# A second group of x in its own buffer, woven into the first group's key blocks

### What does this kernel compute?

```python
mod = (c @ w_mod[l] + b_mod[l])[:, None, :]
shift, scale, gate = jnp.split(mod.astype(jnp.float32), 3, axis=-1)
h = (_standardize(x) * (1.0 + scale) + shift).astype(dt)
proj = h @ w_in[l]
(q_a, k_a, v_a, z_a, q_b, f_b, i_b, z_b, pre_c, post_c, u_c, z_c, g_a, g_b, g_c) = jnp.split(proj, splits, axis=-1)
o_a = _stick_breaking(q_a, k_a, v_a)      # each in heads
...
merged = (sigmoid(g_a) * (y_a @ w_branch[l, 0]) + sigmoid(g_b) * (y_b @ w_branch[l, 1])
          + sigmoid(g_c) * (y_c @ w_branch[l, 2]))
y = merged @ w_out[l]
x = _standardize(alpha * x + (1.0 + gate) * y) * ln_g[l] + ln_b[l]
```

### Which lines change?

- The second group of x (chunk 1) has a buffer of its own, `x1`, in room that is used later for the low and high parts of the fourth chunk; w_mod has eight buffers, in room that the third chunk's parts use later.
- TensorE turns the column tiles of both chunks in one order, `TURNS`, and takes two of the second chunk's key blocks into the loop of the first; these two use the banks `st_ps`.
- The sums of the modulation are taken one tile ahead; the second group's statistics, normalisation and low parts lie between the first group's tiles.
- In the first three chunks ScalarE writes the modulated tile back to PSUM and copies its high part from there, and VectorE takes the low part by one subtraction; GpSimd's pass (`add_shift`) is left to the last two chunks.
- The first four weight splits' low parts are all VectorE's.
- The stores of the first ten key blocks are issued right behind their own eviction; later ones, as before, behind the next.
- The third, fourth and fifth chunks have their statistics, roots, normalisation and turns placed anew.

```diff
+TOGETHER = 2
+FIRST_KEYS = 6
+TURNS = [(0, 0), (0, 1), (0, 2), (0, 3), (1, 0), (1, 1), (0, 4), (1, 2), (0, 5), (1, 3), (0, 6), (1, 4), (0, 7), (1, 5), (1, 6), (1, 7)]
+N_FIRST = len(TURNS)
+TURNS += [(c, k) for c in range(TOGETHER, NC) for k in range(KD)]
+LATE = 2
+MODULATE_AT = {4: 2, 11: 3, 13: 4}
+STATISTICS_AT = {0: 2, 9: 3}
+INVERT_AT = {1: 2, 9: 3}
+NORMALISE_AT = {2: 2, 9: 3}
+IN_PSUM = 3
+STORE_NOW = FIRST_KEYS + 4
...
-        wm = [ev[0][:].rearrange("p a b -> p (a b)"), ev[1][:].rearrange("p a b -> p (a b)"),
-              left[:].rearrange("p a b -> p (a b)")[:, 0:KD * P]]
+        wm = [wm_all[:, j, :] for j in range(8)]
...
             for m in range(MOD):
                 load_mod(m)
                 if m == 1:
                     load_piece(0)
-                if m == 2:
                     load_piece(1)
+                if m == 3:
+                    load_x(1)
                 if m == 7:
                     load_piece(2)
                     load_piece(3)
...
+            for i, (c, k) in enumerate(TURNS[:N_FIRST]):
+                if i in (0, 1):
+                    turn_x(*TURNS[i + 2])
+                if i == 3:
+                    turn_x(*TURNS[4])
+                if 3 <= i < N_FIRST - 2:
+                    turn_x(*TURNS[i + 2])
+                for n in (range(WB) if c == 0 else range(WB, FIRST_KEYS)):
+                    product(n, k)
...
+                if c < IN_PSUM:
+                    nc.scalar.activation(turn_bank(m)[:], turn_bank(m)[:], ACT.Identity, scale=mod[:, 1, k:k + 1],
+                                         bias=mod[:, 0, k:k + 1]).then_inc(y_done, 1)
+                    act.wait_ge(y_done, m + 1)
+                    nc.scalar.activation(h(0, c, k), turn_bank(m)[:], ACT.Copy).then_inc(h_hi_done, 1)
...
                 take(n)
-                if n > 2:
+                if n < STORE_NOW:
+                    store(n)
+                elif n > STORE_NOW:
                     store(n - 1)
...
+            for c, k in TURNS[:N_FIRST]:
+                if c == 0 and 0 < k < 4:
+                    modulation(k)
+                if c == 0 and 4 <= k < KD - 1:
                     modulation(k + 1)
-                low_part(0, k)
-                if k == 2:
+                if (c, k) == (1, 1):
+                    modulation(4)
+                low_part(c, k)
+                if (c, k) == (0, 0):
+                    split(1)
+                if (c, k) == (0, 1):
+                    statistics(1)
+                    invert(1)
+                if (c, k) == (1, 0):
                     split(2)
+                    split(3)
...
+                if c < IN_PSUM:
+                    nc.vector.tensor_tensor(h(1, c, k), turn_bank(m)[:], h(0, c, k).bitcast(F32), ALU.subtract).then_inc(h_lo_done, 1)
+                    return
```

More of the change, by code:

```diff
@@ L114 @@
 TURN_IN = {WB * c + (WB - 2 if c == LAST_PRE else WB - 1): c + 1 for c in range(1, NC - 1)}
-MODULATE_AT = {n - (2 if c == NC - 1 else 1): c for n, c in TURN_IN.items()}
+TOGETHER = 2
[4 more added lines that the diff above has]
+LATE = 2
+TURN_AT = {(n + (k + LATE) // KD, (k + LATE) % KD): (c, k) for n, c in TURN_IN.items() if c < NC - 1 for k in range(KD)}
+TURN_AT |= {(n, k): (c, k) for n, c in TURN_IN.items() if c == NC - 1 for k in range(KD)}
+MODULATE_AT = {4: 2, 11: 3, 13: 4}
[3 more added lines that the diff above has]
+IN_PSUM = 3
+N_IN_PSUM = IN_PSUM * KD
+STORE_NOW = FIRST_KEYS + 4
 N_KEYS = sum(p[0] == "k" for p in PRODUCTS)
@@ L148, in prefix @@
         MOD = 2 * KD
-        hp_hi = sb("hp_hi", [P, KD, PRE_T], F32R)
-        hp_lo = sb("hp_lo", [P, KD, PRE_T], F32R)
+        LAST_AT, LAST_W = CHUNKS[LAST_PRE]
+        hp = [[sb(f"hp{c}_{part}", [P, KD, 512], F32R) for part in ("hi", "lo")] for c in range(TOGETHER)]
+        with nc.sbuf_tensor("a_wm", [P, 8, D], F32) as wm_all:
+            pass
+        hp.append([sb(f"hp{TOGETHER}_{part}", [P, KD, 512], F32R) for part in ("hi", "lo")])
         ho_hi, ho_lo = g["ho_hi"], g["ho_lo"]
+        with nc.sbuf_tensor("a_x1", [P, 4, D], F32) as x1:
+            pass
+        hl_hi, hl_lo = sb("hl_hi", [P, KD, LAST_W], F32R), sb("hl_lo", [P, KD, LAST_W], F32R)
+        hp.append([hl_hi, hl_lo])
         arena = sb("arena", [P, 4 * D])
@@ L178, in prefix @@
         c_loaded, scale_bias = s_("c_loaded"), s_("scale_bias")
-        wm_loaded, wm_used = [s_(f"wm_loaded{i}") for i in range(3)], s_("wm_used")
+        wm_loaded, wm_used = [s_(f"wm_loaded{i}") for i in range(len(wm))], s_("wm_used")
+        rest_loaded, y_done = s_("rest_loaded"), s_("y_done")
         mod_ready = s_("mod_ready")
@@ L182, in prefix @@
         gate_ready, diag_done, gate_rows, gate_done = s_("gate_ready"), s_("diag_done"), s_("gate_rows"), s_("gate_done")
-        x_loaded, w_loaded = [s_(f"x_loaded{i}") for i in range(4)], [s_(f"w_loaded{i}") for i in range(2)]
+        x_loaded, w_loaded = [s_(f"x_loaded{i}") for i in range(8)], [s_(f"w_loaded{i}") for i in range(2)]
         w_hi_done, w_lo_done = s_("w_hi_done"), [s_(f"w_lo_done{i}") for i in range(2)]
@@ L203, in by_act @@
         def by_act(c):
-            return group(c)[::2] if c else group(c)
+            return group(c)[::2] if c >= TOGETHER else group(c)[0:4 - c]
         def key_cols(n):
@@ L210, in key_cols, with x_tile, x_slot, bank @@
             return slice(at, at + width)
+        def x_tile(t):
+            return (x1 if t // 4 == 1 else xt)[:, t % 4, :]
+        def x_slot(t):
+            return t % 4 + 4 * (t // 4 == 1)
         def turn_bank(m):
-            return (tp + st_ps)[m % 4]
+            return tp[m % 2] if m < N_FIRST + KD else (tp + st_ps)[m % 4]
+        def bank(n):
+            return (acc + st_ps)[n] if n < FIRST_KEYS else acc[(n - FIRST_KEYS) % NACC]
+        def bank_before(n):
+            return n - FIRST_KEYS if n < FIRST_KEYS + NACC else n - NACC
         def h(part, c, k):
@@ L241, in load_x @@
             def load_x(c):
-                after(sp, turned, KD * c)
+                if c >= TOGETHER:
+                    sp.wait_ge(turned, TURNS.index((0 if c == TOGETHER else c - 1, KD - 1)) + 1)
                 for t in group(c):
-                    sp.dma_start(xt[:, t % 4, :], x[t * P:(t + 1) * P, :]).then_inc(x_loaded[t % 4], 16)
+                    sp.dma_start(x_tile(t), x[t * P:(t + 1) * P, :]).then_inc(x_loaded[x_slot(t)], 16)
             def load_mod(m):
-                after(sp, wm_used, m - 2)
-                sp.dma_start(wm[m % 3], w_mod[(m % 2) * KD + m // 2]).then_inc(wm_loaded[m % 3], 16)
+                after(sp, wm_used, m - len(wm) + 1)
+                sp.dma_start(wm[m % len(wm)], w_mod[(m % 2) * KD + m // 2]).then_inc(wm_loaded[m % len(wm)], 16)
             load_x(0)
             sp.dma_start(c_row, par["c"][0].partition_broadcast(P)).then_inc(c_loaded, 16)
-            for tile, src in ((b_col[:], "b_mod"), (mask[:], "mask"), (lbt[:, 0, :], "lower_bounds")):
-                sp.dma_start(tile, par[src]).then_inc(par_loaded, 16)
+            sp.dma_start(b_col[:], par["b_mod"]).then_inc(par_loaded, 16)
             for m in range(MOD):
@@ L264, in _ @@
                     load_piece(3)
[L265 to L269, removed]
+            for tile, src in ((mask[:], "mask"), (lbt[:, 0, :], "lower_bounds")):
+                sp.dma_start(tile, par[src]).then_inc(rest_loaded, 16)
+            load_x(2)
+            load_piece(4)
+            load_piece(5)
+            load_x(3)
             load_piece(6)
@@ L295, in turn_x @@
             def turn_x(c, k):
-                m = KD * c + k
+                m = TURNS.index((c, k))
                 if k == 0:
                     pe.wait_ge(xhat_done, 4 * min(c, LAST_PRE) + 4)
-                after(pe, h_part, m - 3)
+                if m < N_IN_PSUM + 2:
+                    after(pe, h_lo_done, m - 1)
+                elif m < N_IN_PSUM + 4:
+                    pe.wait_ge(low_taken, FIRST_KEYS - 1 + (m - 2) % 4)
+                else:
+                    pe.wait_ge(h_part, m - 4 - N_IN_PSUM + 1)
                 for i, t in enumerate(tiles(c)):
-                    mm = nc.tensor.transpose(turn_bank(m)[:, i * P:(i + 1) * P], xt[:, t % 4, k * P:(k + 1) * P], ident[:])
+                    mm = nc.tensor.transpose(turn_bank(m)[:, i * P:(i + 1) * P], x_tile(t)[:, k * P:(k + 1) * P], ident[:])
                 mm.then_inc(turned, 1)
@@ L328, in add_state @@
                 mm.then_inc(i_used, 1)
[L330 to L335, removed]
-                for k in range(KD):
[L337 to L368, removed]
+            def bank_free(n):
+                m = bank_before(n)
+                if m >= 0:
+                    pe.wait_ge(low_taken if m < N_LOW else taken, m + 1)
@@ new lines, in product @@
+            def product(n, k):
+                kind, u, b, c = PRODUCTS[n]
+                if n == FIRST_OF[u] and k % 4 == 0:
+                    j = A_PIECES.index((u, k // 4))
+                    pe.wait_ge(w_lo_done[j % 2], j // 2 + 1)
```

(85 more changed lines are left out.)

47 lines of the change are left out of this document (22 added, 25 removed).

### Where does the old version spend its time?

The page is one execution under the profiler, slowest core; times in us unless marked ns, Lnnn a source line. Parts: engine busy times, 40 slices in busy tenths (PEclk is TensorE's granted clock), DMA queues, the critical chain, the costliest instruction groups (busy, mean ns, idle before and its releaser), DMA issues. The chain is left out here.

```text
span 828.2 us, 13561 instructions; the slowest of 8 cores (818.9 to 828.2 us)
## 1 busy us (share of the span) xinstructions
PE 752.8 (91%) x5472; PEld 708.8 (86%) x5472; DVE 447.4 (54%) x623; ACT 318.4 (38%) x513; POOL 284.7 (34%) x272
## 2 busy tenths in 40 slices
PE   1677798999999999999999899897899999999984
PEld 1456688999999889998899899897899999999984
DVE  5686555332433340024300369939487987888586
ACT  3215225321212121121211332243387777777441
POOL 0342022210102130011300676734467677697111
PEclk9979899999999999999999999998999999999998
DMA  8772653684423010020100627493468594672671
GB/s 274 213 232 69 228 172 83 166 259 161 178 90 102 0 32 34 1 64 1 58 8 1 219 96 222 134 234 116 111 154 207 145 239 138 181 202 77 191 242 51
DMA packets 52846, 111.53 MB, mean 135 GB/s; under 512 B 4912, under 2 KB 26416, under 8 KB 51760
## 3 DMA queue, kind: packets, MB, share of 16 engines
q1 hardware_dynamic: 38960, 90.74, 37.8%
q10 hardware_dynamic: 13824, 19.93, 7.7%
HBM read 89.68 MB, written 18.87 MB: 131 GB/s over the span
## 5 line engine op out<-in xcount | busy, mean ns | idle before, releaser
L76 POOL TENSOR_TENSOR w_lo<-w_raw,w_hi 128x1024 fp32r<-128x1024 f32 x30 | 75.2, 2507 | 192.0 <-ACT w_hi L70 191.9
L84 PE MATMUL a_acc<-w_hi,a_hp_hi 128*128 128x256 f32 x448 | 128.8, 287 | 0.0
L84 PE MATMUL a_acc<-w_lo,a_hp_hi 128*128 128x256 f32 x448 | 126.7, 283 | 0.0
L84 PE MATMUL a_acc<-w_hi,a_hp_lo 128*128 128x256 f32 x448 | 126.7, 283 | 0.0
L84 PE MATMUL a_acc<-a_hp_hi,w_hi 128*128 128x512 f32 (+1 forms) x256 | 100.4, 392 | 4.5 <-POOL a_hp_lo L706 4.5
L84 PE MATMUL a_acc<-a_hp_lo,w_hi 128*128 128x512 f32 (+1 forms) x256 | 96.4, 377 | 0.0
L84 PE MATMUL a_acc<-a_hp_hi,w_lo 128*128 128x512 f32 (+1 forms) x256 | 96.0, 375 | 0.0
L1769 POOL TENSOR_TENSOR c_hit<-c_hit,c_left 128x512 f32<-128x512 f32 (+1 forms) x64 | 75.3, 1179 | 45.2 <-DVE c_left L1639 43.7
L70 ACT ACTIVATE w_hi<-w_raw 128x1024 fp32r<-128x1024 f32 x70 | 72.2, 1054 | 37.8 <-DMA w_raw<-in_w_all 18.7
L84 PE MATMUL b_acc<-ho_hi,w_hi 128*128 128x256 f32 (+1 forms) x256 | 76.2, 298 | 11.6 <-DVE w_lo L76 7.7
L84 PEld LDWEIGHTS a_acc<-w_hi,a_hp_hi 128*128 128x128 f32 x448 | 84.8, 189 | 0.0
(11 more groups left out here) (242 smaller groups left out, 1864.6 us busy)
## 6 DMA issues: line engine op xcount, KB each, us to landing
w_raw<-in_w_all SPq DMA_DIRECT2D x70, 512.0 KB, 5.5
a_arena<-in_x SPq DMA_DIRECT2D x16, 512.0 KB, 8.2
values<-a_ev ACTq DMA_DIRECT2D x32, 256.0 KB, 2.2
b_raw<-in_w_all SPq DMA_DIRECT2D x16, 512.0 KB, 4.7
keys<-a_ev ACTq DMA_DIRECT2D x24, 256.0 KB, 3.6
a_ev<-in_w_mod SPq DMA_DIRECT2D x11, 512.0 KB, 7.8
a_arena<-in_w_mod SPq DMA_DIRECT2D x8, 512.0 KB, 4.8
k_hl<-keys SPq DMA_DIRECT2D x8, 512.0 KB, 7.5
```

The costliest lines, as they stand in the source:

```text
L76: return engine.tensor_tensor(w["lo"][unit % 2][:, cols], w["raw"][place][:], w["hi"][unit % 2][:, cols].bitcast(F32), ALU.subtract)
L84: mm = nc.tensor.matmul(out, a, b, start=start and n == 0, stop=stop and n == 2)
```

### What were the times without the change?

| What | Before |
|---|---|
| Time, median of 3 runs | 833.6 us (831.42 to 834.36) |
| Profiled execution, its own time | 829.93 us |
| Its span on the slowest core (core 3) | 828.2 us |
| Spans of the 8 cores | 818.9 to 828.2 us |
| TensorE (PE) busy | 752.8 us, 91% |
| VectorE (DVE) busy | 447.4 us, 54% |
| ScalarE (ACT) busy | 318.4 us, 38% |
| GpSimd (POOL) busy | 284.7 us, 34% |
| DMA moved | 111.53 MB, mean 135 GB/s |
| PE busy from 164 to 200 us | 36.00 of 36.00 us |
| PE busy from 200 to 400 us | 198.92 of 200.00 us |
| PE busy from 400 to 828 us | 396.51 of 428.00 us |

### Faster or slower?

The edit cost 2.1% of the run time.

The change made the kernel slower: 852.53 us (847.84 to 856.95, 4 runs) against 833.98 us for the kernel before; the ratio is 1.0208, with a 95% interval of 1.0161 to 1.0254. 814 us was forecast. A few executions in which one die ran disturbed are left out of every ratio, so that a median given beside one can be higher than it.

A forecast was written before the change was run, and what follows sets the result against it. The prediction took TensorE to set the pace, but starved and slowed from 18 to 83 us by the throttled modulation. Gains of 16 + 4 = 20 us from 833.98 us gave 814 us, with 80% between 806 and 824.

The forecast's parts named there:

- The first term: Up to the sixth key block: eight buffers keep loads going, so six blocks end near 66 us instead of 82, 16 us gained.
- the two evictions at 81.48 us: Before the change, 18 to 83 us: the second group's two blocks, held by late statistics, are evicted together at 81.48 us.
- The second term: Behind the sixth key block: earlier statistics and storing with the eviction shorten waits, less some ScalarE cost; 4 us gained.
- The rival: VectorE takes two weight splits and second group's low parts; its chain serialises, later groups start late: 838 us, slower 0.05.
- Two ScalarE passes a tile: In the first three groups, may stall the turns behind two PSUM banks; counted against the gain, no size of its own.
- Issuing each store with its eviction: Behind the first six blocks: shortens waits such as 7.88 us before the eviction at 117.60 us; part of 4 us gained.

### Why was the prediction wrong?

814 us was forecast and 852.53 us measured, against 833.98 before. The forecast was a sum of two terms: 16 us gained up to the sixth key block, and 4 us gained behind it.

**The first term was mis-sized; its mechanism held.** That the freed loads would no longer throttle the modulation was right: behind 13.3 us VectorE (core 3) never waited for a block of w_mod, the modulation's weights. But the last pair of sums was added at 64.96 us, later than the 58.80 us before and not at the forecast 57, since VectorE's own order now held them: its work, and waits of up to 2.49 us each for ScalarE's modulated tiles. It takes the second group's statistics at 27 to 33 us, and only then the third tile's sums, at 33.60 us; TensorE sat idle for 8.54 us before 39.26 us. And 15 us of TensorE's work lay behind the last sum, not 8: the products had fallen behind while it waited. The six blocks ended at 80.7 us over the cores, against 84.1 before; 3.4 us in place of 16.

**A row was misread on the way.** The prediction took the two evictions at 81.48 us in the kernel before for those of the second group's two blocks. They are the first group's third and fourth; the second group's two, blocks 5 and 6, were evicted at 97.36 and 99.43 us on that core. So in the kernel before four of the six blocks are out when the sixth is multiplied. After the change six finished blocks stand in a row, the first of them evicted at 77.9 us, and the forecast had no term for getting them out.

**The second term failed in sign, and this is the step that turned the result.** From the sixth block's end to the twentieth's eviction the kernel before needs 72.2 us (156.3 - 84.1) and the kernel after 94.3 us (175.0 - 80.7): 22.1 us lost in place of 4 gained. The prediction took what stands behind the first six blocks to be unchanged or better, and put no price on the place of the evictions in ScalarE's and VectorE's programs. ScalarE now has all sixteen tiles of the first two groups ahead of its first eviction. That eviction came 10 us later than before (77.9 against 67.6 us), the sixth 16.2 us later (112.8 against 96.6), and whatever stood behind them was late as well.

**The main cause of the loss that the runs show** is where the third and fourth groups' statistics and normalisation stand among these late evictions. Moved, with two blocks' products also placed later, they gave back some 10 of the 18.55 us. The fourth group's statistics waited, by program order, for the low part of the ninth block (the eighth, before the change), and started at 132.38 us where the kernel before started them at 118.84; TensorE stood still for 7.63 us before that group's turns. The third group's stood ahead of the first low part, and TensorE waited 4.41 us for a bank. With these placements alone moved, the last key block was evicted 9.4 us earlier, half of the 18.7 us, and the wait of 7.63 us (core 3) fell to 0.88 us (core 4). That kernel's own time, 849.85 us, was too spread to prove it (ratio 1.017, 1.0085 to 1.0254). The mean core span, which leaves out dies whose granted clock averaged under 0.955, was 7.8 us shorter (837.5 against 845.3 us). With blocks 5 and 6 also multiplied behind the loop, an edit that alone changed nothing (854.01 us), the time was 843.37 us: 10.5 us of the loss back, and outside the kernel after's interval (1.0082, 1.0044 to 1.012, against 1.0161 to 1.0254). The waits also went with a lower clock: on the slowest core the granted clock of 83 to 164 us was 0.96 before the change, 0.83 after it and 0.94 in that kernel.

**Slow stores were a smaller part.** With 16 columns stored in place of a whole block, the last eviction came 10.3 us earlier in the kernel after and 5.5 us earlier in the kernel before: 4.8 us of the difference. The mean core spans fell by 13.6 and 7.8 us: 5.8 us of difference. The kernel's time did not fall (852.9 us), because two of its cores ran at a lower clock. The two parts overlap, as the stores delay the evictions that the statistics waited for, and cannot be added.

**The rival** named was VectorE, loaded with two splits and the low parts and made serial by in-order waits, with 838 us. It was near in kind, a program order that serialises, with too low a chance and price. VectorE's busy time fell (44.40 us from 18 to 83 us, against 45.70), so it was its order and not its load that told.

**Two points on the parts of the change.** Two ScalarE passes a tile were feared as a cost: putting the third group back to one pass, on top of the other two edits, gained nothing (mean core span 834.3 against 834.9 us; 850.9 against 843.37 us in the time, intervals overlapping). What the second pass costs on the first sixteen tiles, ahead of the first eviction, no run shows. Issuing each store with its eviction was counted as a gain, and it is one: undone on top of the other two edits, it cost about 17 us (859.49 against 843.37 us; ratios 1.0286 and 1.0082).

**What stays open** is the last 7 us. Three holders are possible, and no run separates them. One is ScalarE's order: sixteen tiles ahead of the first eviction, and eight more ahead of the evictions of blocks 5 and 6. Moving the kernel after's eight behind those two evictions brought the last eviction 2.8 us forward and left the mean core span about where it was (843.6 against 845.3 us); the sixteen were not moved. The second is the new place of the fourth group's statistics in the kernel of 843.37 us, ahead of the seventh eviction: ScalarE waits 9.24 us for them there, and the block leaves at 120.2 us against 105.7 before the change. The third is the slower stores, whose 5 to 6 us were measured only with the statistics in the change's own order.

### What carries over to other kernels?

A program that starts work earlier on one engine has to be checked at the next hand-over: write down, for each in-order engine, when each finished bank is evicted before and after, and what stands behind it. A wait for data that is only ready later (statistics of a group whose load has not landed, a modulation that needs turns) should not stand ahead of an eviction that frees a bank, nor behind one that is late for other reasons. And where buffers come free by a store's landing, the store should go out at once.

### What did the runs show of the hardware?

- The same key stores landed more slowly. A store of 256 KB landed in 5.8 us (median) after the change and in 3.6 us before, and the stores' queue took 10.0% of 855.2 us for 19.93 MB in place of 7.7% of 828.2 us. Stores of 8 KB landed in 1.6 us in both. After the change all eight cores evict within 2.3 us of each other (first eviction at 76.7 to 79.0 us); before they were spread over 65 to 71 us. That their coming together slows them is a guess that no run isolates, and it cannot be all: in the kernel of 843.37 us the first evictions stood almost as close (75.1 to 78.0 us), and the stores landed in 3.6 to 4.8 us on cores 0, 2, 5 and 7, against 4.8 to 5.9 us on the same cores after the change. The Trainium skill, DMA: Bandwidth & Descriptors, "Latency and other measured facts", says that the wait for the receipt from HBM grows with its load; no run here varied that load by itself.
- The granted clock of a pair of cores can stay at 0.81 through work that keeps TensorE busy throughout, while the others have 1.00. With small stores in the kernel after, cores 0 and 1 had 0.81 from 164 to 200 us and 0.90 from 200 to 300 us, and cores 2 and 3 of the same die had 1.00. With the modulation moved behind two evictions, cores 2 and 3 had the same 0.81 and 0.90 in the same windows, and the other six had 1.00. The two kernels' slowest cores were 19 and 11 us behind the slowest core of the other die (851.1 against 832.0 us, 856.5 against 845.2 us). The kernel's time is that of the slowest core, so such a pair can hide what an edit does; the spans of the other cores show it.
